# Weight splits of the token products in another order: one decoder step on eight cores

## What was changed

Three units get other high buffers: 4 and 14 buffer 2, which unit 16 was the first to use (the extra wait moves with it), and 15 buffer 1 instead of 0. The splits of the first two units stand ahead of the last residual of the first FFN and of the copies of its tokens. The sigmoid table is loaded by a small activation ahead of the f gate. TensorE multiplies q, then the query products (`w_uq`), then g. Units 12 and 13 are split during the eighth head. TensorE makes the latent product of the sample (`sample_mm`) ahead of units 12 and 13 instead of behind them, and units 14 and 15 are split behind the mixed heads' last copies. VectorE splits one unit more ahead of each of the first mixer's residual halves (units up to 17 ahead of the first and 18 ahead of the second). Behind an FFN, ScalarE rounds one unit more ahead of the norm, and in the last FFN it loads the log table early.

```diff
--- before.py
+++ after.py
@@ -193,7 +193,7 @@
 N_EARLY = 1
 RAW_BEFORE, RAW_USE = _uses(RAW_SLOT)
 
-HI_SLOT = [0, 1, 4] * 3 + [0, 1, 0, 1, 0, 1, 0]
+HI_SLOT = [0, 1, 4, 0, 2, 4, 0, 1, 4, 0, 1, 0, 1, 0, 2, 1]
 assert len(HI_SLOT) == N_MID
 HI_SLOT += [(2, 3, 1, 0)[n % 4] for n in range(N_T - N_MID)]
 HI_BEFORE, _ = _uses(HI_SLOT)
@@ -621,7 +621,7 @@
             nc.scalar.wait_ge(*step(f"t_loaded{RAW_SLOT[n]}", 16 * RAW_USE[n]))
             if HI_BEFORE[n] is not None:
                 nc.scalar.wait_ge(*step("unit_used", HI_BEFORE[n] + 1))
-            elif n >= N_MID:
+            if n in (N_MID - 2, N_MID + 1):
                 nc.scalar.wait_ge(*step("ot_mm", 1))
                 nc.scalar.wait_ge(*step("state_stored", 32))
             _, _, chunks, width = T_UNITS[n]
@@ -981,6 +981,8 @@
             act.wait_ge(*step("lat_log", 2))
             act.activation(lat_fac, lat_fac, ACT.Exp, scale=-0.5).then_inc(S("lat_factor"), 1)
             highs(8)
+            act.wait_ge(*step("small_set", 1))
+            act.activation(small[0:1, 102:103], small[0:1, 103:104], ACT.Sigmoid)
             act.wait_ge(*step("unit_used", TU0["f"] + 2))
             for b in range(5):
                 out = kk[:, b, :] if b < 4 else z_f[:]
@@ -1065,6 +1067,7 @@
                 if t == 7:
                     act.wait_ge(*step("g_turned", 1))
                     act.activation(g_t[:].rearrange("p h t -> p (h t)"), bank[7][:, 0:BH * W], ACT.Copy).then_inc(S("g_t_kept"), 1)
+                    highs(N_MID - 2)
                     act.wait_ge(*step("ot_mm", 1))
                     act.activation(o_b[:].rearrange("p h t -> p (h t)"), bank[6][:, 0:BH * W], ACT.Square).then_inc(S("o_squared"), 1)
                 if t == 8:
@@ -1073,16 +1076,11 @@
                     act.activation(fac, bank[7][:, 0:BH * W], ACT.Ln, bias=const("eps", 1), scale=1.0 / DK).then_inc(S("o_log"), 1)
                     act.wait_ge(*step("o_log", 1))
                     act.activation(fac, fac, ACT.Exp, scale=-0.5).then_inc(S("o_factor"), 1)
-                if t == HEADS:
-                    highs(N_MID - 3)
-                if t == HEADS + 1:
-                    highs(N_MID - 2)
             act.wait_ge(*step("o_gated", 1))
             act.activation(mix_hi[:, BH:2 * BH, :], o_b[:], ACT.Copy).then_inc(S("mix_hi_done"), 1)
             act.wait_ge(*step("o_mm", HEADS))
             act.activation(mix_hi[:, 0:BH, 0:WP], bank[3][:, 0:BH * W].rearrange("p (c t) -> p c t", t=W)[:, :, 0:WP], ACT.Copy) \
                 .then_inc(S("mix_hi_done"), 1)
-            highs(N_MID)
             act.wait_ge(*step("sample_mm", 1))
             for odd in range(2):
                 rows = slice(odd * VDIM, (odd + 1) * VDIM)
@@ -1144,7 +1142,8 @@
                     x_high(FFN_NORM[no] + 1, 0)
                 else:
                     last_square(0)
-                highs(n0 + DOWN_N + 3)
+                    act.activation(small[0:1, 102:103], small[0:1, 103:104], ACT.Ln)
+                highs(n0 + DOWN_N + 4)
 
             def conv():
                 def gate_kept(j, k):
@@ -1187,6 +1186,7 @@
                 x_high(C_NORM + 1, 0)
                 highs(n + 7)
 
+            highs(N_MID)
             highs(N_MID + 2)
             x_high(0, 0)
             highs(N_MID + 3)
@@ -1305,12 +1305,12 @@
                     prefetch(call.n + 2 * d)
                     if call.part == 0 and d:
                         dve.wait_ge(*step("x_added", 2 * d))
+                    if call.part and d == KC - 1:
+                        lows(1)
                     add_residual(d, call.groups + d, both_halves(call.n + 2 * d + 1))
                     if d < KC - 1 or not call.part:
                         prefetch(call.n + 2 * d + 1)
                     if call.part:
-                        if d == KC - 1:
-                            lows(1)
                         gained_dve(d)
 
             split_lo(0)
@@ -1343,6 +1343,7 @@
                 down(call)
 
 
+            lows(2)
             for i in range(2):
                 dve.wait_ge(*step("xw_turned", i + 1))
                 dve.tensor_scalar(x_tok[:, 512 * i:512 * (i + 1)], bank[i][win, :], const("real", 1, win, first=4), None, ALU.mult).then_inc(S("xw_kept"), 1)
@@ -1420,10 +1421,9 @@
 
             dve.wait_ge(*step("log_f", 2))
             dve.tensor_scalar(lf[:, 3, :], lf[:, 3, :], const("before", 1), None, ALU.mult).then_inc(S("log_masked"), 1)
-            lows(11)
+            lows(12)
             dve.wait_ge(*step("log_high", 1))
             dve.tensor_tensor(lf_lo[:], lf[:], lf_hi[:], ALU.subtract).then_inc(S("log_low"), 1)
-            lows(12)
 
             for i in range(2):
                 dve.wait_ge(*step("q_mm", i + 1))
@@ -1554,6 +1554,8 @@
                     dve.wait_ge(*step("att_mm", 1))
                     dve.tensor_tensor(att[:], bank[6][win, 0:BH * W].rearrange("p (h t) -> p h t", h=BH),
                                       const("pairs", W, win).unsqueeze(1).to_broadcast([W, BH, W]), ALU.mult).then_inc(S("att_kept"), 1)
+                if t == HEADS - 1:
+                    lows(N_MID - 2)
                 if t > SX_TOP:
                     sample_steps(t)
                 if KV_STEP <= t < KV_STEP + BH:
@@ -1570,13 +1572,11 @@
                     dve.wait_ge(*step("o_normed", 1))
                     dve.wait_ge(*step("g_t_kept", 1))
                     dve.tensor_tensor(out, fac, g_t[:].rearrange("p h t -> p (h t)"), ALU.mult).then_inc(S("o_gated"), 1)
-                    lows(N_MID - 2)
             dve.wait_ge(*step("mix_hi_done", 1))
             dve.tensor_tensor(mix_lo[:, BH:2 * BH, :], o_b[:], mix_hi[:, BH:2 * BH, :], ALU.subtract).then_inc(S("mix_lo_done"), 1)
             dve.wait_ge(*step("mix_hi_done", 2))
             dve.tensor_tensor(mix_lo[:, 0:BH, 0:WP], bank[3][:, 0:BH * W].rearrange("p (c t) -> p c t", t=W)[:, :, 0:WP], mix_hi[:, 0:BH, 0:WP], ALU.subtract) \
                 .then_inc(S("mix_lo_done"), 1)
-            lows(N_MID)
             dve.wait_ge(*step("mix_hi_done", 4))
             for odd in range(2):
                 rows = slice(odd * VDIM, (odd + 1) * VDIM)
@@ -1607,11 +1607,11 @@
 
             def short_end(no, n):
 
-                lows(n + 1)
+                lows(n + (2 if no == 0 else 1))
                 residual(no, 0)
                 x_gain(no, 0)
                 x_low(no, 0)
-                lows(n + 2)
+                lows(n + (3 if no == 0 else 2))
                 residual(no, 1)
                 x_gain(no, 1)
                 x_low(no, 1)
@@ -1728,6 +1728,7 @@
                 gated_taps(1)
                 mix_low(1)
 
+            lows(N_MID)
             short_end(0, N_MID)
             for no in (1, 2):
                 ffn(no)
@@ -1923,6 +1924,10 @@
                 done = turned(bank[0][0:NOPE + ROPE, blocks[b]], kv_tok[:, b, KV_LORA - NOPE:LAT], ident)
             done.then_inc(S("pe_turned"), 1)
 
+            wait("i_kept", 2)
+            for part in project("q", COLS, (1,), False):
+                part()
+
             wait("kt_lo_kept", CC)
             wait("w_uq_loaded", 16)
             wide = HEADS // 2 * (NOPE + ROPE)
@@ -1930,8 +1935,7 @@
                 for c in range(QC):
                     done = mm(bank[6 + i][win, 0:wide], cq_gained[:, c, :], w_uq[:, c, i * wide:(i + 1) * wide], start=c == 0, stop=c == QC - 1)
                 done.then_inc(S("q_mm"), 1)
-            wait("i_kept", 2)
-            for part in project("q", COLS, (1,), False) + project("g", COLS, (2,), False):
+            for part in project("g", COLS, (2,), False):
                 part()
 
             wait("masks_made", 2)
@@ -2159,15 +2163,15 @@
                 unit(n, [(bank[6 + int(T_UNITS[n][0][-1])][win, :], slice(0, W))], mix_hi, mix_lo, not last_half, last_half, within=within)
 
 
-            wait("mix_lo_done", 1)
-            mix_unit(False)
-            mix_unit(False)
             wait("lat_t_kept", 1)
             for h in range(HEADS):
                 at = HEADS * NOPE + h // 2 * P
                 for c in range(CC):
                     done = mm(bank[0][:, h:h + 1], w_ukv[:, c, at:at + P], lat_t[:, c, h:h + 1], start=c == 0, stop=c == CC - 1)
             done.then_inc(S("sample_mm"), 1)
+            wait("mix_lo_done", 1)
+            mix_unit(False)
+            mix_unit(False)
             wait("mix_lo_done", 4)
             mix_unit(True)
             mix_unit(True, lambda: x_turn(0, 0))
```

## What the kernel has to compute

```python
def half_ffn(x, g, w_gate, w_up, w_down):
    h = rms_norm(x, g)
    return x + 0.5 * ((jax.nn.silu(h @ w_gate) * (h @ w_up)) @ w_down)
...
    c_q, c_kv, k_pe, q_b, f_b, i_b, g_b = jnp.split(h @ w_in, cuts, axis=-1)
    cq = rms_norm(c_q, g_q)
    q = (cq @ w_uq).reshape(b, L, A_HEADS, A_NOPE + A_ROPE)
...
    o_a = attend(q_nope, q_pe, ckv, kpe)
    o_b, s_new = hgrn2(q_b, f_b, i_b, g_b, lb, g_out, s0)
    y = jnp.concatenate([o_a, o_b], axis=-1) @ w_out
...
    xp = half_ffn(xp, norm_g[layer, 0], *ffn_a)
    xp = xp + yp
    xp = half_ffn(xp, norm_g[layer, 2], *ffn_b)
```

## Baseline

| | |
|---|---|
| median of 3 runs | 966.94 us (957.55 to 971.02) |
| profiled execution, span | 961.5 us (cores 948.0 to 961.5) |
| TensorE busy | 904.0 us (94%) |
| VectorE, ScalarE busy | 682.1 us (71%), 515.6 us (54%) |
| granted clock at 580 to 590, 590 to 600, 600 to 612 us | 0.50, 0.72, 0.72 |
| DMA share at 540 to 580, 580 to 620, 700 to 800, 900 to 961 us | 0.45, 1.00, 1.00, 0.61 |
| TensorE's wait for low parts in 700 to 730 and in 800 to 820 us | 1.9 us each |

### Profiler output for the unedited kernel

One profiled execution on the slowest core, in us unless ns is written; L12 is line 12 of the kernel. 1 busy time (PEld: TensorE's weight loads), 2 busy tenths in 40 slices (PEclk: granted clock), 3 DMA queues, 4 the chain that ended last, 5 costly groups with the idle time before them and its releaser, 6 DMA issues.

```text
span 961.5 us, 15960 instructions; the slowest of 8 cores (948.0 to 961.5 us)
## 1 busy us (share of the span) xinstructions
PE 904.0 (94%) x5741; PEld 723.3 (75%) x5741; DVE 682.1 (71%) x800; ACT 515.6 (54%) x612; POOL 46.7 (5%) x51
## 2 busy tenths in 40 slices
PE   5999999999999998999998998899999999989996
PEld 4999999999999998877576676556655665546663
DVE  5789985448999665366432624788978897979894
ACT  5655552215555434344341324677777777758773
POOL 0000000000000000301036000000000000010000
PEclk9999999999999999999986876899999999999999
DMA  7513333423322651542257069999999999999990
GB/s 226 127 71 100 101 85 94 135 82 89 110 90 85 164 174 51 184 152 88 72 152 213 18 200 332 349 330 334 345 326 340 338 345 318 345 338 341 325 334 12
DMA packets 35027, 190.29 MB, mean 198 GB/s; under 512 B 4580, under 2 KB 4622, under 8 KB 18373
## 3 DMA queue, kind: packets, MB, share of 16 engines
q1 hardware_dynamic: 24486, 122.72, 39.8%
q10 hardware_dynamic: 7200, 52.43, 16.1%
q0 software_dynamic: 3264, 14.12, 4.9%
HBM read 187.91 MB, written 0.89 MB: 196 GB/s over the span
## 4 chain that ended last, share of the span: by engine, by line
PE 82%; DVE 6%; issue 5%; ACT 4%; DMA 2%; DVEq 0%; SPq 0%; ACTq 0%
PE banks L670 13%; PE banks L672 13%; PE banks L671 13%; PE banks L1786 6%; PE banks L1788 6%; PE banks L1787 6%; PE banks L502 5%; PE banks L504 5%; PE banks L503 5%; DVE sb_t_lo L637 3%; ACT sb_t_hi L628 2%; DMA sb_x<-in_x 1%; PE banks L2072 1%; PE banks L2058 1%; DMA sb_w_uk<-in_w_uk 1%
## 5 line engine op out<-in xcount | busy, mean ns | idle before, releaser
L637 DVE TENSOR_TENSOR sb_t_lo<-sb_t_raw,sb_t_hi 128x2048 fp32r<-128x2048 f32 (+2 forms) x131 | 292.7, 2261 | 41.1 <-ACT sb_t_hi L628 40.7
L628 ACT ACTIVATE sb_t_hi<-sb_t_raw 128x2048 fp32r<-128x2048 f32 (+2 forms) x131 | 246.6, 1896 | 84.6 <-PE banks L672 79.4
L670 PE MATMUL banks<-sb_t_hi,sb_x_hi 128*67 128x512 f32 (+1 forms) x336 | 128.2, 382 | 8.3 <-DVE sb_t_lo L637 7.6
L672 PE MATMUL banks<-sb_t_hi,sb_x_lo 128*67 128x512 f32 (+1 forms) x336 | 127.4, 379 | 0.0
L671 PE MATMUL banks<-sb_t_lo,sb_x_hi 128*67 128x512 f32 (+1 forms) x336 | 127.2, 378 | 0.0
L504 PE MATMUL banks<-sb_a_hi,sb_w_lo 128*128 128x258 f32 x352 | 99.8, 283 | 0.0
L502 PE MATMUL banks<-sb_a_hi,sb_w_hi 128*128 128x258 f32 x352 | 99.5, 283 | 0.2 <-DVE sb_a_lo L1256 0.2
L503 PE MATMUL banks<-sb_a_lo,sb_w_hi 128*128 128x258 f32 x352 | 99.4, 282 | 0.0
L1786 PE MATMUL banks<-sb_sum_hi,sb_w_hi 128*128 128x258 f32 x288 | 82.2, 285 | 3.8 <-DVE sb_gate L1272 2.2
L1787 PE MATMUL banks<-sb_sum_lo,sb_w_hi 128*128 128x258 f32 x288 | 81.4, 283 | 0.0
L1788 PE MATMUL banks<-sb_sum_hi,sb_w_lo 128*128 128x258 f32 x288 | 81.4, 283 | 0.0
(11 more groups left out here) (399 smaller groups left out, 1919.0 us busy)
## 6 DMA issues: line engine op xcount, KB each, us to landing
sb_t_raw<-in_w_t SPq DMA_DIRECT2D x77, 1024.0 KB, 19.1
sb_t_raw<-in_w_t ACTq DMA_DIRECT2D x50, 1024.0 KB, 19.9
sb_w_raw<-in_w_group SPq DMA_DIRECT2D x36, 512.0 KB, 4.4
sb_raw<-in_w SPq DMA_DIRECT2D x16, 384.0 KB, 3.6
sb_raw<-in_w SPq DMA_DIRECT2D x16, 320.0 KB, 4.7
sb_raw<-in_w SPq DMA_DIRECT2D x8, 512.0 KB, 7.5
sb_x<-in_x SPq DMA_DIRECT2D x4, 516.0 KB, 11.3
sb_t_raw<-in_w_t SPq DMA_DIRECT2D x2, 768.0 KB, 7.9
```

Source lines behind the costliest of these rows:

```text
L628: nc.scalar.activation(t_hi[HI_SLOT[n]][:, 0:chunks * width], t_raw[RAW_SLOT[n]][:, 0:chunks * width], ACT.Copy).then_inc(S("unit_hi"), 1)
L637: nc.vector.tensor_tensor(t_lo[RAW_SLOT[n]][:, 0:chunks * width], t_raw[RAW_SLOT[n]][:, 0:chunks * width], t_hi[HI_SLOT[n]][:, 0:chunks * ...
L670: nc.tensor.matmul(out, token_hi(k), wh, start=first and i == 0, stop=False)
L672: mm = nc.tensor.matmul(out, token_lo(k), wh, start=False, stop=last and i == len(parts) - 1)
```

## Timing with the edit

New time over old: 0.9864, so faster.

The changed kernel takes 946.72 us (median of 4 runs, 944.50 to 952.06). The ratio to the kernel before is 0.9864, 95% interval 0.9832 to 0.9897: faster by 1.4%, about 13 us of 960. The ratio leaves out disturbed runs of the kernel before, so the gain that it shows is smaller than that between the two medians (966.94 and 946.72 us, 2.1%). The cores' spans end 16.4 us earlier in the profile (mean 937.9 us after 954.3).

The account below looks back on a forecast made before the run. The prediction took TensorE to bound the kernel where the change acts, each unit waiting for ScalarE's rounding and VectorE's subtraction. It summed 9 - 4 + 7 + 1.3 = 13 us off 966.9, so 954 us, range 944 to 964.

Parts of the forecast that it names:

- 9 - 4 + 7 + 1.3 = 13 us off: Whole kernel: 9 us gained ahead of the heads, 4 lost at the mixed heads, 7 gained at two joints, 1.3 at the end.
- The way to the other side that was thought strongest: New waits ahead of the residuals cost 15 us with slow clock, the stream holds back the joints' gain; ends at 969 us.
- Ahead of the heads, 9 us expected: Before the heads: TensorE's waits of 6.2 us for low parts and 1.1 us for the gate covered, with slow matmuls 9 us.
- At the mixed heads, 4 us of loss expected: Mixed heads: waits of 3.54 and 1.46 us go, new waits of some 6 and 2 us come; 4 us lost.
- 1.9 + 2.3 + 2.3 + 0.7 - 1.4 = 5.8: Middle of unit 15: rounding, two subtractions and residual behind unit 14, less 1.4 us of TensorE work; some 6 us wait.
- the latent product (3.63 us) fills the wait of 3.54 us: At the mixed heads: the moved latent product, priced at 3.63 us, takes the place of TensorE's wait of 3.54 us.
- At the joints and the end, 8.3 us expected: Tail: 7 us gained at two joints behind the first FFNs, 1.3 us from the table load on the final chain.
- 1.5 us of slow matmuls behind each: At the two tail joints: besides each 1.9 us wait for a late split, 1.5 us of slow matmuls goes too.
- the full weight stream gives little back: From 580 us on DMA is full, but the last weights land some 14 us ahead of use; little gain is given back.

## Afterwards

### Why the prediction was right

**The main cause.** The changed kernel is 1.4% faster (ratio 0.9864, 0.9832 to 0.9897), mainly because TensorE no longer waits 6.2 us for weight splits and 1.1 us for the sigmoid gate and its table load in the input projection ahead of the heads, and no longer runs slow matmuls behind these waits. (A split is ScalarE's rounding of a weight unit and VectorE's subtraction for the low part.) With the edits of that stretch alone the kernel took 947.79 us, 1.05% less than before (0.9826 to 0.9965), and ScalarE's first copy of the keys, the mark at the end of that stretch, came at 478.4 us instead of 488.2 (mean of the eight cores). A second, smaller gain at the end of the FFNs (6.3 us) is mostly spent by a new loss around the mixed heads (5.1 us).

**The sum was 9 - 4 + 7 + 1.3 = 13 us off; the ratio says 13, the spans of the profiled executions 16.4.** That the ratio gives the forecast 13 us is in part luck: terms were missed in both directions, as the next paragraphs say. The forecast time of 954 us was taken from a median of 966.9 us; the measured 946.72 us lies in the range of 944 to 964. By the ratio, the runs of the kernel before that compare with it lie near 960 us (946.7 / 0.9864), which is why the time came lower than forecast while the difference fits. The way to the other side that was thought strongest, 15 us lost by the new waits and no gain at the joints, did not come about; by the prediction's own terms it would have ended at 966.9 - 9 + 15 - 1.3 = 971.6 us, and not at 969.

**Ahead of the heads, 9 us expected: measured 9.7 (488.2 to 478.6 us at the keys).** The total hides two errors that cancel. Beside the waits of 7.3 us, 1.7 us were expected for slow matmuls. On the profiled core both of the first waits, 2.49 us at 379.79 us and 1.58 us at 392.87 us, had 13 to 15 matmuls behind them that started 0.24 us apart instead of 0.13, some 3 us together (on three of the eight cores about half as many). On the other hand the query products between q and g brought almost nothing: from the f gate to the keys it is 52.0 us after 52.5 before. They cover the wait of 1.77 us for the last unit of the projection, but q, now first, waits 1.34 us for VectorE's copy of the i products.

**At the mixed heads, 4 us of loss expected: measured 5.3 in the stretch, 4.7 with FFN 1.** The new waits are as forecast. In the middle of unit 15, the last of the mixed heads' output projection, TensorE waits 6.08 us for the first residual half, where 1.9 + 2.3 + 2.3 + 0.7 - 1.4 = 5.8 was worked out, and 1.99 us for the second half ahead of unit 17, where 2 was. With one unit fewer split ahead of each half the first became 3.9 us and the second vanished, the stretch went from 40.1 to 35.2 us (34.8 in the kernel before), and 2.2 of the 4.9 us came back as cost in FFN 1. With everything around this projection put back, the spans were 5.1 us shorter.

**One term of that step failed: "the latent product (3.63 us) fills the wait of 3.54 us".** It was wrong in two ways. Moved to the end of the heads, where the granted clock is 0.50 (1.2 GHz), the 32 matmuls took 6.99 us, 3.4 us more than they were priced at. And the wait did not need them. With the product put back behind units 12 and 13 and their early splits kept, TensorE went on to unit 12 without that wait on all eight cores: VectorE no longer has two subtractions of 2.3 us ahead of the low parts that unit 12 waits for. What the product's new place does cover is the next wait, of 1.2 us, and the slow matmuls behind it (14 on core 0, 0.43 us apart instead of 0.23, some 3 us). With the product put back it took 3.63 us again, both of these returned, and the stretch was 40.5 us instead of 40.1: 3.4 us paid and some 4 us saved.

**At the joints and the end, 8.3 us expected: measured 6.3 (2.3 + 2.7 + 1.3).** A joint is the place where one FFN of the tail is followed by the next part, FFN 2 or the convolution. The 6.3 us are the difference to the changed kernel with the rounding behind the FFNs and the log table put back, which took 952.43 us. The waits of 1.9 us are gone and the load of 1.28 us has left the final chain. The term that failed is "1.5 us of slow matmuls behind each". The size is right where they come (7 or 8 matmuls 0.43 us apart instead of 0.23), but in the kernel before they came behind the first joint on three of eight cores, with only these edits put back on one, and behind the second joint its profiled core had none. The stretch of the second joint shrinks by 2.7 us on every core all the same: the wait of 1.9 us goes, and 0.7 us of later waits with it. What a wait does to the clock is thus not a fixed price.

From the kernel before to the changed one the same three stretches (FFN 2, the convolution, the end) shrink by more, 8.9 us (4.8 + 2.8 + 1.3), close to the 8.3 expected, but not for the reason given: some 2 us of it lie in FFN 2 on cores that ran ahead and waited for weights (102.1 us on core 6, where ScalarE waited 18.5 us for them, after 97.2 us on the slowest core, where it waited for none).

The Trainium skill, page "ScalarE: Activation LUTs", section "What ACT_TABLE_LOAD costs", gives about 1283 ns for a table load and about 1380 ns more for a drain, 2.66 us in all. The trace agrees on the load (1.28 us). Moved off the chain, it saved 1.3 us (8.5 to 7.2), and no further drain showed.

**That the full weight stream gives little back held, but with less room than thought.** FFN 3 takes 93.2 us after 93.4. With everything around the mixed heads' output projection put back, ScalarE of the slowest core waited 23.8 us for weights in FFN 3 (6.8 us on the slowest core of the changed kernel), TensorE 4.5 us for low parts, and that FFN took 99.5 us. Whether a further gain ahead of the FFNs would be lost there stays open: with only the residual order put back the spans were almost as short (933.5 us after 932.8), and FFN 3 took 93.0 us.

**Not forecast: the heads took 80.0 us instead of 82.4.** All six kernels with the early splits took 78.7 to 81.1 (mean of cores). Single cores of one kernel differ more than that, from 74.5 us on one core of the kernel before to 89.2 on another. Whether the earlier start helps the clock or this was chance stays open: only one execution of the kernel before was profiled.

### What to carry to other kernels

When a split is moved ahead of a residual, follow the buffer that it needs. A unit that shares its buffer with one still being multiplied ties everything behind it in the same engine's program to that multiplication; here four short steps in a row (one rounding, two subtractions, one residual half) put 6 us into the middle of a product. Price a moved instruction at the clock of the place where it will stand, not where it stood, and count waits that the new order makes, not only those that it covers. When two edits are meant for one wait, ask whether one of them covers it alone; here the early splits did, and the place of the moved product was worth 0.4 us. Work out each stretch alone: 16 us here are three gains, one loss, and 2.4 us in the heads that were not forecast.

### What was not expected of the hardware

- The same 32 matmuls of one column took 6.99 us at a granted clock of 0.50 and 3.63 us behind units that had brought it to full speed. For 512 columns the starts were 0.43 and 0.23 us apart. The Trainium skill, page "TensorE: Matmul & The Clock Gate", section "Wait — 56ns, not 53.3ns?", gives 426.7 ns cold and 215.7 ns warm for 512 columns. The trace agrees on the first; the second measured 0.23 us here.
- One and the same wait of 1.9 us was followed by a clock of 0.81 in one execution and 1.00 in another; with the edits ahead of the heads alone, the cores of one execution differ in this (0.83 in 695 to 705 us on core 0, 1.00 in 690 to 700 us on core 1). Core 0 passed FFN 2 in 97.2 us and core 1 in 95.7. Of eight cores each, slow matmuls followed this wait on three in the kernel before, on four with the edits ahead of the heads alone, and on one with the joints put back.
- The cores of one execution, with the same program, reach the end of the heads up to 15.6 us apart (562.7 and 578.3 us in the kernel before), though they reach the keys within 2.7 us of each other. Those that are ahead are then held up: cores 6 and 7 took 102.1 and 100.9 us for FFN 2 with a DMA share of 1.00, the slowest core 97.2 us.
